# A hybrid decoder layer on one core: DVE, POOL and PE steps around the memory's projections in another order, and values as 512-column matmuls

## The chip, the core and the metric

The kernel runs on one core of a Trainium2 chip. Five engines work side by side and meet only at semaphores: PE (TensorE, matmuls), DVE (VectorE), ACT (ScalarE), POOL (GpSimd) and SP, which here issues every DMA. The metric is device time in microseconds (us) of one execution, as the median of several runs. A profile is of one execution.

## What is computed

One layer: token mixing by four head groups (S5, mLSTM, RWKV-7, MoBA attention), cross-attention into 256 memory tokens, and a SwiGLU feed-forward block, each between two RMS norms. 256 tokens, model width 1024, all in float32.

```python
proj = h @ w_in                                     # 256 x 1024 @ 1024 x 3080 (12 blocks of 256 columns, gates apart)
y = concat(s5_mixer(u), mlstm_mixer(p), rwkv7_mixer(p), moba_mixer(p))
x = x + post(rms_norm(y, per group) @ w_out)
q = rms_norm(x) @ wq;  k, v = split(rms_norm(mem) @ wkv)      # k and v: 256 x 1024 each
x = x + post(softmax(q k^T / 16) v @ wo)
gu = rms_norm(x) @ ffn_w_in                         # 1024 x 5632
x = x + post((silu(gu[:, :2816]) * gu[:, 2816:]) @ ffn_w_out)
```

`s5_mixer` is a complex linear recurrence over time. `rwkv7_mixer` inverts small triangular matrices (64 x 64 per head and half chunk) and then solves for `U`.

## The kernel before, in words

**Weights.** They arrive in slots of 2048 columns, two halves each, over two ring slots (three later). A weight product is done as three matmuls per tile (`mm3`, L396): ACT copies a half to a rounded type (the high part, `highs`, L172 of its block, the copy itself at L369), DVE subtracts to get the rest (`rests`, L375), and PE adds high x high, high x rest and rest x high. `high_part(i)` waits until the earlier half in the same buffer has been used by PE, `rest(i)` waits for high part i, PE waits for rest i (`wait_rest`), and SP's next load of a ring slot waits for both rests of its halves. In the feed-forward block POOL does every second rest. Halves 18 to 23 (`mb_q`, `mb_k`, `mb_v`) alternate between the buffers `wm` and `wk`; halves from 24 on (`H_WKV`, the memory's projections `wkv0` to `wkv5`) alternate between `wm` and a second buffer that lies over POOL's working memory, so ACT waits for `rotated_back` 2 before half 25 (L1312).

**Order.** Every engine's program is written out by hand and runs in that order, so what stands behind a wait on an engine waits too. All chains pass through eight PSUM banks: PE's `pe_open` waits until the bank's last user has evacuated it.

**The steps that matter here.**
- PE, L618 to L765: `rw_wag`, `rw_k`, ... , `mb_q`, `mb_k`, `mb_v` (weight products, 48 matmuls of 256 columns each), and between them the levels of the triangular inverse: `level_p(n)` (needs POOL's `level_mask(n)` and DVE's `level_update(n-1)`), ACT's `level_evac(n)`, `level_x(n)`, DVE's `level_update(n)`. After level 3 comes `ml_qk`, then `level_p(4)`, `wkv(0)`, `s5_out(1)`, `level_x(4)`, `ml_qk`, `level_p(5)`, `wkv(1)`.
- The S5 path, four quarters q: PE `s5_in(2q)`, `s5_in(2q+1)`; ACT `s5_driving`; POOL `rotate(q)` (six multiplies and adds, L1060 to L1067); DVE `scan(q)` (four scans, L1766 and L1767); POOL `rotate_back(q)` (four multiplies, L1076); PE `s5_out(q)`. POOL's order before: `rotate(0)`, masks 1, 2, 3, `rotate_back(0)`, `rotate(1)`, mask 4, `rotate_back(1)`, `rotate(2)`, mask 5, and so on.
- The memory: DVE multiplies the eight tiles of `mem_h` by its norm (L1807), ACT makes the high part `h_high` (L1306) once PE is through with the old one, DVE the rest `h_rest` (L1585), and `wkv(0)` starts.
- After `wkv(2)`: PE `mb_scores` 0 to 2, `s5_out(2)`, `corner_t` (the last corner of the inverse), `mb_scores(3)`, `solve_u(0)`; DVE `solve_rhs(0)`, `mb_biased` 0 to 2, `scan(3)`, a rest, `corner()` (L1802), `mb_biased(3)`, `solution(0)`. `solve_u(0)` needs `corner()`.
- The values `v` are four slots, `wkv4` to `wkv7`, as 48 matmuls of 256 columns each (L427); the first gate and up pair of the feed-forward block (`first_pair`, L923) likewise, 96 in all.

Of the kernel before, what the change touches and what calls it, by code (L numbers as in the profile page):

```python
# [7 lines left out]
ALU = mybir.AluOpType  # L8
# [78 lines left out]
def trunk_kernel(nc, x_t, x_rows, mem_t, consts_d, params_d, weights_d, gains_d, rel_scratch, out):  # L87
    ctx = ExitStack()
    with ctx:
# [233 lines left out]
        def split_half(i):  # L323
# [3 lines left out]
            if i < H_WKV:  # L327
                return w_mb[i % MID_BUFS]
# [63 lines left out]
        def _(pe):  # L392
# [46 lines left out]

            def split_token_major(first, tag, banks, act, order, last_kts, arrive, between=None, at_end=None):  # L440
# [34 lines left out]
            def wkv(i, b, parts=(0, 1)):  # L475
                if i < 4:
                    split_channel_major(S_WKV + i, f"wkv{i}", b, h_split, None if i else mem_arrives, parts)
                else:
                    split_values(S_WKV + i, f"wkv{i}", b, h_split, parts)
# [293 lines left out]
            wkv(2, 1)  # L773
            mb_scores(0, 7)
# [3 lines left out]
            corner_t(0, 4)  # L778
            corner_t(1, 6)
# [21 lines left out]
            wkv(4, 1, (0,))  # L801
            solve_u(1, 4)
            wkv(4, 1, (1,))
# [12 lines left out]
            for h in range(NH):  # L816
                mb_turn(h, (2, 0, 5, 7)[h])
            wkv(5, 1, (0,))
# [3 lines left out]
            o = pe_open(pe, "mean", 4)  # L822
            moved(pe, "rw_y")
            mm(o[:, :], const("pair_ones"), flat(Yrw)).then_inc(full[4], 1)
# [6 lines left out]
            wkv(5, 1, (1,))  # L831
# [3 lines left out]
            group_sumsq("gn_mb", 3, 7)  # L835
# [29 lines left out]
            split_values(S_V6, "wkv6", 4, h_split, (1,))  # L865
# [29 lines left out]
            moved(pe, "wkv7")  # L895
            for h in range(XH):
                o = v3(pe_open(pe, f"xo{h}", h)[:, :], T)
                moved(pe, f"xp{h}")
                for d in range(2):
# [23 lines left out]
            def first_pair(m, e, parts=(0, 1)):  # L923

                name = f"gu{m}"
                if e + parts[0] == 0:
                    pe_open(pe, name, 4 + m)
                o = bank[4 + m][:, 256 * e:256 * (e + 1)]
                for j in parts:
                    i = 2 * (S_FIN + e) + j  # L930
                    if m == 0:
                        wait_rest(pe, i)
                    if e == 0:
                        moved(pe, f"fft{2 * m + j}")
                    for k in range(4):
                        kt = 4 * j + k
                        last = mm3(o, [x[:, kt, m * P:(m + 1) * P] for x in h_split], [x[:, k, :] for x in split_half(i)],
                                   e + kt == 0, kt == KD - 1)
                    if m == 1 and e + j < 2:
                        used(last, i)  # L940
                if e + parts[-1] == 2:
                    last.then_inc(full[4 + m], 1)
                    if m == 1:
                        half_user[2 * S_FIN + 3] = name
# [86 lines left out]
        def _(pool):  # L1031
# [61 lines left out]
            level_mask(2)  # L1093
            level_mask(3)
            rotate_back(0)
# [15 lines left out]
        def _(act):  # L1111
# [55 lines left out]
            def wkv_evac(i):  # L1167
                project(f"wkv{i}", kx[:, 2 * i:2 * i + 2, :] if i < 4 else vx[:, :, (i - 4) * 256:(i - 3) * 256])
# [61 lines left out]
            for name, out_, b in (("rw_w", G, 0), ("rw_a", ab, 2)):  # L1230
# [3 lines left out]
                e.then_inc(free_of(name), 1)  # L1234
# [1059 lines left out]
```

## Time and profile before

| | |
|---|---|
| median of 3 runs | 509.06 us (508.49 to 510.1) |
| the profiled execution's own time | 507.5 us |
| its span, first to last instruction | 505.4 us |
| mean granted TensorE clock | 0.982 of full speed |
| PE busy | 483.3 us, 96% of the span |
| DVE, ACT, POOL busy | 375.7, 258.3, 166.1 us |

The span is what the trace covers; 2.1 us of the execution lie around it. Clock figures are shares of 2.4 GHz, so 0.50 is the lower level, 1.2 GHz. Where a row of the timeline ends in square brackets, the engine was idle for that long just before, and the name behind the arrow ended the wait.

### The profile page before, as it was taken

To read this page: it belongs to the slowest core of one execution; us is meant where nothing else is said; L and a number is where in the kernel's file an instruction comes from. 1 tells how busy PE (TensorE), PEld (TensorE's weight loads), DVE (VectorE), ACT (ScalarE), POOL (GpSimd) and SP (SyncE) were. 2 spreads that over 40 slices of the span, in tenths; PEclk is the share of its full clock that TensorE was granted. 3 is DMA by queue.
4 is the path that set the end of the run, shared out by engine and by line. 5 is a ranking of instruction groups with operands and counts; after the bars stand their busy time and mean duration, and the time that the engine had idled before them with its cause. 6 is when DMAs were issued, how large, how long until landed. Compare 5 with 4: busy or idle time off the path is not lost.

```text
span 505.4 us, 9070 instructions
## 1 busy us (share of the span) xinstructions
PE 483.3 (96%) x3770; PEld 438.9 (87%) x3770; DVE 375.7 (74%) x464; ACT 258.3 (51%) x419; POOL 166.1 (33%) x99
## 2 busy tenths in 40 slices
PE   6999899987799899999999999999999999999995
PEld 3999698967699689889999888999999999988884
DVE  3898999996478667689655656799999999962134
ACT  5778784414433145667845747544544444443432
POOL 0004517698956420000000000343344333443460
PEclk9999999979899799999999999999999999999999
DMA  7885238220222202535555260364555455545602
GB/s 261 347 313 182 84 97 320 85 84 1 84 86 84 83 6 103 227 127 207 209 177 199 84 249 10 122 244 167 178 199 206 168 183 208 194 155 190 219 19 83
DMA packets 12692, 78.96 MB, mean 156 GB/s; under 512 B 1483, under 2 KB 2156, under 8 KB 4076
## 3 DMA queue, kind: packets, MB, share of 16 engines
q1 hardware_dynamic: 12652, 78.38, 43.2%
q8 instruction: 30, 0.49, 0.4%
q14 instruction: 10, 0.08, 0.0%
HBM read 76.54 MB, written 1.84 MB: 155 GB/s over the span
## 4 chain that ended last, share of the span: by engine, by line
PE 80%; DVE 10%; ACT 3%; issue 3%; POOL 1%; DMA 1%; SPq 0%; DVEq 0%; ACTq 0%
PE bank L394 79%; DVE we_rest L375 3%; POOL arena L1076 1%; DMA kx<-x_t 1%; ACT we_high L369 1%; DVE bank L1592 1%; DVE arena L1774 1%; DVE arena L1767 1%; DVE arena L1766 1%; DVE wk_rest L375 0%; DVE arena L1645 0%; DVE arena L1662 0%; ACT h_high L1306 0%; ACT arena L1225 0%; PE bank L861 0%
## 5 line engine op out<-in xcount | busy, mean ns | idle before, releaser
L375 POOL TENSOR_TENSOR w_rest<-ring,w_high 128x1024 fp32r<-128x1024 f32 x20 | 48.4, 2420 | 199.2 <-ACT w_high L369 199.2
L394 PE MATMUL bank<-h_high,w_high 128*128 128x256 f32 x384 | 102.9, 283 | 0.0
L369 ACT ACTIVATE w_high<-ring 128x1024 fp32r<-128x1024 f32 x64 | 67.3, 1057 | 69.4 <-PE bank L394 69.3
L394 PE MATMUL bank<-h_rest,w_high 128*128 128x256 f32 x352 | 99.6, 283 | 0.0
L394 PE MATMUL bank<-h_high,w_rest 128*128 128x256 f32 x320 | 90.6, 283 | 0.0
L394 PEld LDWEIGHTS bank<-h_high,w_high 128*128 128x128 f32 x384 | 71.7, 192 | 0.4 <-issue 0.4
L375 DVE TENSOR_TENSOR w_rest<-ring,w_high 128x1024 fp32r<-128x1024 f32 x38 | 48.5, 1283 | 30.1 <-ACT w_high L369 30.1
L394 PEld LDWEIGHTS bank<-h_rest,w_high 128*128 128x128 f32 x352 | 67.6, 192 | 0.0
L394 PEld LDWEIGHTS bank<-h_high,w_rest 128*128 128x128 f32 x320 | 61.4, 192 | 0.0
L394 PE MATMUL bank<-arena 64*64 64x64 f32 (+7 forms) x768 | 46.3, 251 | 3.7 <-ACT arena L1119 1.6
L394 PEld LDWEIGHTS bank<-arena 64*64 64x64 f32 (+4 forms) x768 | 37.8, 143 | 12.5 <-issue 2.8
L369 ACT ACTIVATE w_high<-third_slot 128x1024 fp32r<-128x1024 f32 x30 | 31.3, 1055 | 27.0 <-PE bank L394 26.9
L394 PE MATMUL bank<-h_high,we_high 128*128 128x256 f32 x128 | 38.0, 297 | 3.5 <-DVE we_rest L375 3.4
L1562 DVE RECIPROCAL fft<-fft 128x512 f32<-128x512 f32 (+1 forms) x12 | 37.0, 3086 | 0.4
L394 PE MATMUL bank<-h_rest,we_high 128*128 128x256 f32 x128 | 37.3, 292 | 0.0
L394 PE MATMUL bank<-h_high,we_rest 128*128 128x256 f32 x128 | 37.2, 291 | 0.0
L375 DVE TENSOR_TENSOR w_rest<-third_slot,w_high 128x1024 fp32r<-128x1024 f32 x20 | 24.9, 1260 | 15.5 <-ACT w_high L369 15.4
L375 POOL TENSOR_TENSOR w_rest<-third_slot,w_high 128x1024 fp32r<-128x1024 f32 x10 | 24.1, 2411 | 32.5 <-ACT w_high L369 32.5
L394 PE MATMUL bank<-w_high,act_high 128*128 128x512 f32 x80 | 31.2, 390 | 0.0
L394 PE MATMUL bank<-w_rest,act_high 128*128 128x512 f32 x80 | 31.1, 389 | 0.0
L394 PE MATMUL bank<-w_high,act_rest 128*128 128x512 f32 x80 | 31.1, 389 | 0.0
L1076 POOL TENSOR_TENSOR arena<-arena 128x512 f32<-128x512 f32 x16 | 24.8, 1577 | 17.9 <-DVE arena L1767 17.9
(346 smaller groups left out, 1259.8 us busy)
## 6 DMA issues: line engine op xcount, KB each, us to landing
ring<-weights SPq DMA_DIRECT2D x49, 1024.0 KB, 4.8
third_slot<-weights SPq DMA_DIRECT2D x15, 1024.0 KB, 4.8
gain<-gains SPq DMA_DIRECT2D x3, 512.0 KB, 5.9
cst<-consts SPq DMA_DIRECT2D x1, 1216.0 KB, 7.3
par<-params SPq DMA_DIRECT2D x1, 1168.0 KB, 10.4
kx<-x_t SPq DMA_DIRECT2D x2, 512.0 KB, 5.8
ring<-weights SPq DMA_DIRECT2D x2, 512.0 KB, 6.7
vx<-mem_t SPq DMA_DIRECT2D x1, 1024.0 KB, 9.8
```

The source lines that it names most:

```text
L369: nc.scalar.activation(split_half(i)[0], raw_half(i), ACT.Copy).then_inc(S["w_high"], 1)
L375: e.tensor_tensor(rest_, raw_half(i), high.bitcast(F32), ALU.subtract).then_inc(rest_done(i)[0], 1)
L394: return nc.tensor.matmul(out_, lhsT, rhs, start=start, stop=stop, skip_group_check=True)
L1076: last = g.tensor_tensor(pr[:, x], a_, b_, ALU.mult)
L1562: return v.reciprocal(x, x)
L1592: v.tensor_tensor(o, o, copies(rstd_x[0:rows_], n), ALU.mult).then_inc(S["x_scaled"], 1)
L1766: v.tensor_tensor_scan(t1[:, i, :], decay, t1[:, i, :], 0.0, ALU.mult, ALU.add)
L1767: last = v.tensor_tensor_scan(t2[:, i, :], decay, t2[:, i, :], 0.0, ALU.mult, ALU.add)
L1774: v.tensor_tensor(v3(A[:, i, :], 256), v3(o[:, :], 256), copies(mask2, 2), ALU.mult).then_inc(free_of(f"A{i}"), 1)
```

## The change

It has five parts.

1. **Half 12 earlier.** ACT makes the high parts of halves 12 and 13 before its two sine instructions instead of after them; DVE does the rest of half 12 before the decay chain (L1688 to L1703) instead of after it.
2. **S5 and the memory's norm.** DVE does `scan(0)` before `rests(21)` and `level_update(1)`; POOL does `rotate_back(0)` before mask 3; the memory's norm moves from before `level_update(1)` to after `level_update(2)` and the rests of halves 22 and 23.
3. **First memory quarter in two parts.** Half 25 goes into the buffer `wk`, free after `mb_v`, so ACT's wait for `rotated_back` 2 moves behind `wkv0`'s evacuation. PE runs `ml_qk(0)`, the first half of `wkv(0)`, `ml_qk(1)`, `level_p(4)`, `s5_in(4)`, `s5_in(5)` (other banks), the second half of `wkv(0)`, `level_x(4)`, `s5_out(1)`. DVE's `scan(1)` moves behind `level_update(3)`, between the two `h_rest`.
4. **Corner ahead of scores.** PE's `corner_t` moves ahead of `mb_scores` 0 to 2; DVE's `scan(3)` and `corner()` ahead of `mb_biased` 0 to 2 and the rest.
5. **512 columns.** Values and the first gate and up pair are done as 512-column matmuls, half as many; the weights' layout in memory and some banks and evacuations follow.

```diff
-            if i < H_WKV:
+            if i < H_WKV or i == H_WKV + 1:
                 return w_mb[i % MID_BUFS]
...
+            def split_wide_values(halves, names, banks, act, parts):
...
+                    w = [flat(x) for x in split_half(i)]
+                    for m in range(2):
+                        for k in range(2):
+                            kt = 2 * j + k
+                            last = mm3(bank[banks[m]][:, :], [x[:, kt, m * P:(m + 1) * P] for x in act],
+                                       [x[:, 512 * k:512 * (k + 1)] for x in w], kt == 0, kt == KD - 1)
...
```

On PE:

```diff
             level_x(3, 1)
-            s5_in(4, 2)
-            s5_in(5, 1)
-
             ml_qk(0, 2)
+            wkv(0, 1, (0,))
             ml_qk(1, 0)
             level_p(4, 0, 4)
             level_p(4, 1, 6)
-            wkv(0, 1)
-            s5_out(1, 3)
+            s5_in(4, 5)
+            s5_in(5, 7)
+            wkv(0, 1, (1,))
             level_x(4, 0)
             level_x(4, 1)
+            s5_out(1, 3)
...
             wkv(2, 1)
+            corner_t(0, 4)
+            corner_t(1, 6)
             mb_scores(0, 7)
             mb_scores(1, 0)
             mb_scores(2, 2)
             s5_out(2, 3)
-            corner_t(0, 4)
-            corner_t(1, 6)
...
-            wkv(4, 1, (0,))
+            values_low(0)
             solve_u(1, 4)
-            wkv(4, 1, (1,))
+            values_low(1)
...
-            wkv(5, 1, (0,))
+            values_low(2)
...
-            wkv(5, 1, (1,))
+            values_low(3)
...
-                    split_values(S_V6, "wkv6", 4, h_split, (0,))
+                    values_high(0)
...
-            split_values(S_V6, "wkv6", 4, h_split, (1,))
+            values_high(1)
...
-                split_channel_major(S_WQ + i, f"q{i}", (5, 6, 4, 7)[i], ox_split, None if i else xat_arrives)
+                split_channel_major(S_WQ + i, f"q{i}", (0, 2, 6, 7)[i], ox_split, None if i else xat_arrives)
...
-                    split_values(S_V7, "wkv7", 5, h_split, (h // 2,))
+                    values_high(2 + h // 2)
...
-            first_pair(0, 0)
-            first_pair(0, 1, (0,))
+            first_pair(0, (0, 1, 2))
             turn_block(1)
-            first_pair(0, 1, (1,))
-            first_pair(1, 0)
-            first_pair(1, 1)
+            first_pair(0, (3,))
+            first_pair(1, (0, 1, 2, 3))
```

On POOL:

```diff
             level_mask(2)
+            rotate_back(0)
             level_mask(3)
-            rotate_back(0)
```

On ACT:

```diff
+            highs(14)
             act.wait_ge(S["sincos"], 1)
             a.activation(cos, cos, ACT.Sin, bias=const("half_pi"), scale=-TAU).then_inc(S["sincos"], 1)
             a.activation(sin, sin, ACT.Sin, scale=TAU).then_inc(S["sincos"], 1)
             a.preload_act_table_set(LN_EXP)
-            highs(14)
...
-            project_values("mb_v", mbv)
+            highs(H_WKV + 1)
             act.wait_ge(S["mem_ready"], 1)
+            wait_full(act, "mb_v")
             for j in range(2):
                 ks = slice(4 * j, 4 * j + 4)
                 a.activation(h_split[0][:, ks, :], mem_h[:, ks, :], ACT.Copy).then_inc(S["h_high"], 1)
+            project_values("mb_v", mbv)
+            highs(H_WKV + 2)
...
-            s5_driving(4)
-            s5_driving(5)
-            act.wait_ge(S["rotated_back"], 2)
-            highs(H_WKV + 2)
...
                 wkv_evac(i)
+                if i == 0:
+                    act.wait_ge(S["rotated_back"], 2)
...
             level_evac(4)
+            s5_driving(4)
+            s5_driving(5)
             wkv_done(0)
```

On DVE (`H_MID` is 18, `H_WKV` is 24):

```diff
             project_scaled("s5_u", s5u)
+            rests(13)
             moved(dve, "rw_w")
...
-            dve.wait_ge(S["rstd_m"], 1)
-            for k in range(KD):
-                last = v.scalar_tensor_tensor(mem_h[:, k, :], mem_h[:, k, :], prm("norm_mem")[:, k:k + 1], rstd_m,
-                                              ALU.mult, ALU.mult)
-            last.then_inc(S["mem_ready"], 1)
-
+            scan(0)
             rests(H_MID + 3)
             level_update(1)
             rests(H_MID + 4)
-            scan(0)
...
             level_update(2)
             rests(H_MID + 6)
+            dve.wait_ge(S["rstd_m"], 1)
+            for k in range(KD):
+                last = v.scalar_tensor_tensor(mem_h[:, k, :], mem_h[:, k, :], prm("norm_mem")[:, k:k + 1], rstd_m,
+                                              ALU.mult, ALU.mult)
+            last.then_inc(S["mem_ready"], 1)
...
+            rests(H_WKV + 1)
+            h_rest(2, mem_h)
+            level_update(3)
             scan(1)
-
-            level_update(3)
-            for j in range(2):
-                h_rest(2 + j, mem_h)
+            h_rest(3, mem_h)
...
+            rests(H_WKV + 2)
             ml_weight(0)
...
             solve_rhs(0)
+            scan(3)
+            corner()
             mb_biased(0)
             mb_biased(1)
             mb_biased(2)
-            scan(3)
             rests(H_WKV + 8)
-            corner()
             mb_biased(3)
```

## Rows read from the trace of the kernel before

**Rows 1.** Page, part 1: busy time, share and instructions of each engine.
```profile
PE 483.3 (96%) x3770; PEld 438.9 (87%) x3770; DVE 375.7 (74%) x464; ACT 258.3 (51%) x419; POOL 166.1 (33%) x99
```
**Rows 2.** Waits of PE: waited for, us in total, times, longest.
```profile
PE bank L394 <- issue: 4.0, 1, 4.0
...
PE bank L394 <- ACT arena L1119: 1.6, 1, 1.6
PE bank L394 <- DVE arena L1802: 1.5, 1, 1.5
PE bank L394 <- ACT fft L1498: 0.6, 1, 0.6
```
**Rows 3.** Windows: bounds, length, busy (PE, PEld, DVE, ACT, POOL), clock, DMA.
```profile
103.00:120.40 17.40, 16.12 (x172) 13.68 (x172) 13.70 (x26) 3.24 (x8) 15.28 (x10) 0.80 0.18 61
120.40:141.10 20.70, 15.06 (x186) 13.04 (x186) 11.80 (x14) 8.23 (x11) 17.73 (x12) 0.92 0.15 53
163.00:184.20 21.20, 19.66 (x148) 14.93 (x148) 13.80 (x29) 6.62 (x20) 8.74 (x6) 0.84 0.14 51
209.00:505.40 296.40, 290.54 (x1946) 268.61 (x1945) 212.82 (x200) 152.51 (x243) 75.84 (x31) 1.00 0.45 162
```
**Rows 4.** Windows, the same columns: four short stretches at the lower clock.
```profile
105.00:108.00 3.00, 3.00 (x22) 1.52 (x20) 3.00 (x7) 0.06 (x1) 3.00 (x2) 0.50 0.00 0
112.00:114.50 2.50, 2.50 (x13) 2.50 (x13) 0.92 (x4) 0.00 (x0) 2.42 (x3) 0.50 0.37 157
129.00:132.00 3.00, 2.83 (x13) 2.86 (x14) 2.28 (x2) 0.13 (x1) 2.92 (x2) 0.50 0.02 5
170.00:176.00 6.00, 6.00 (x30) 5.06 (x30) 2.85 (x6) 0.70 (x3) 4.20 (x4) 0.50 0.47 175
```
**Rows 5.** Timeline of PE: start, duration, line, operation, count, idle before and releaser.
```profile
53.87 0.35 PE L394 MATMUL bank<-h_high,we_high 128*128 128x256 f32 x1 [1.66 <-DVE we_rest L375]
54.06 0.28 PE L394 MATMUL bank<-h_rest,we_high 128*128 128x256 f32 x1
...
55.98 0.28 PE L394 MATMUL bank<-h_high,we_rest 128*128 128x256 f32 x1
...
104.28 0.69 PE L394 MATMUL bank<-arena,par 128*32 128x256 f32 x4 [1.91 <-POOL arena L1076]
...
169.82 3.27 PE L394 MATMUL bank<-arena 64*64 64x64 f32 x16 [1.54 <-DVE arena L1802]
...
189.71 2.12 PE L394 MATMUL bank<-arena 64*64 64x64 f32 x16
...
454.68 0.39 PE L394 MATMUL bank<-w_rest,act_high 128*128 128x512 f32 x1
...
455.82 0.39 PE L394 MATMUL bank<-w_high,act_high 128*128 128x512 f32 x1
```
**Rows 6.** Chain of waits around 76 us: start, us, what ran or was waited for.
```profile
76.67 0.95 issue
```
**Rows 7.** Timeline of DVE: memory's norm, a row scan, first scan of quarter 1.
```profile
86.72 3.24 DVE L1807 SCALAR_TENSOR_TENSOR vx<-vx,par,arena 128x256 f32<-128x256 f32 x8
...
98.36 1.67 DVE L1822 TENSOR_TENSOR_SCAN arena<-cst,arena 4x256 f32<-4x256 f32 x1
...
116.29 1.11 DVE L1766 TENSOR_TENSOR_SCAN arena<-small,arena 128x256 f32<-128x256 f32 x1 [3.37 <-POOL arena L1067]
```
**Rows 8.** Timeline of POOL: rotate(1), rotate_back(1), rotate(2), mask 5.
```profile
105.71 5.35 POOL L1061 TENSOR_TENSOR arena<-arena 128x512 f32<-128x512 f32 x1
111.14 1.28 POOL L1063 TENSOR_TENSOR arena<-arena 128x512 f32<-128x512 f32 x1
...
119.63 6.92 POOL L1076 TENSOR_TENSOR arena<-arena 128x512 f32<-128x512 f32 x4 [1.79 <-DVE arena L1767]
126.72 1.27 POOL L1060 TENSOR_TENSOR arena<-arena 128x512 f32<-128x512 f32 x1 [0.17 <-POOL arena L1076]
...
137.22 1.24 POOL L1086 TENSOR_TENSOR arena<-arena,cst 128x256 f32<-128x256 f32 x2
```

More of the change, by code:

```diff
@@ L438, in split_values, with values_low, values_high @@
                     used(last, i, name if j else None)
+            def split_wide_values(halves, names, banks, act, parts):
+                if 0 in parts:
+                    for name, b in zip(names, banks):
+                        pe_open(pe, name, b)
+                for j in parts:
+                    i = halves[j]
+                    wait_rest(pe, i)
+                    w = [flat(x) for x in split_half(i)]
[4 more added lines that the diff above has]
+                                       [x[:, 512 * k:512 * (k + 1)] for x in w], kt == 0, kt == KD - 1)
+                        if j == 3:
+                            last.then_inc(full[banks[m]], 1)
+                    if j < 3:
+                        used(last, i)
+                    else:
+                        half_user[i] = names[1]
+            def values_low(*parts):
+                split_wide_values([H_WKV + 8 + j for j in range(4)], ("wkv4", "wkv5"), (1, 7), h_split, parts)
+            def values_high(*parts):
+                split_wide_values([2 * S_V6, 2 * S_V6 + 1, H_V7, H_V7 + 1], ("wkv6", "wkv7"), (4, 5), h_split, parts)
             def split_token_major(first, tag, banks, act, order, last_kts, arrive, between=None, at_end=None):
@@ L475, in wkv @@
             def wkv(i, b, parts=(0, 1)):
[L476 to L479, printed above, removed]
+                split_channel_major(S_WKV + i, f"wkv{i}", b, h_split, None if i else mem_arrives, parts)
             def s5_in(i, b):
@@ L898, in _ @@
                 moved(pe, f"xp{h}")
+                if h % 2 == 0:
+                    moved(pe, f"wkv{h + 4}")
+                    moved(pe, f"wkv{h + 5}")
                 for d in range(2):
@@ L921, in _, with first_pair @@
                               at_end=lambda: turn_block(0))
[L923 to L928, printed above, removed]
+            def first_pair(m, parts):
+                if 0 in parts:
+                    pe_open(pe, f"gu{m}", 4 + m)
                 for j in parts:
-                    i = 2 * (S_FIN + e) + j
+                    i = H_FIN + j
                     if m == 0:
                         wait_rest(pe, i)
[L933 to L939, printed above, removed]
+                    if j % 2 == 0:
+                        moved(pe, f"fft{2 * m + j // 2}")
+                    w = [flat(x) for x in split_half(i)]
+                    for k in range(2):
+                        kt = 2 * j + k
+                        last = mm3(bank[4 + m][:, :], [x[:, kt, m * P:(m + 1) * P] for x in h_split],
+                                   [x[:, 512 * k:512 * (k + 1)] for x in w], kt == 0, kt == KD - 1)
+                    if m == 1 and j < 3:
                         used(last, i)
-                if e + parts[-1] == 2:
+                if 3 in parts:
                     last.then_inc(full[4 + m], 1)
                     if m == 1:
-                        half_user[2 * S_FIN + 3] = name
+                        half_user[H_FIN + 3] = f"gu{m}"
             def turn_first_pair():
@@ L1167, in wkv_evac, with values_evac @@
             def wkv_evac(i):
-                project(f"wkv{i}", kx[:, 2 * i:2 * i + 2, :] if i < 4 else vx[:, :, (i - 4) * 256:(i - 3) * 256])
+                project(f"wkv{i}", kx[:, 2 * i:2 * i + 2, :])
+            def values_evac(i):
+                o = wait_full(act, f"wkv{i}")
+                c0 = 512 * ((i - 4) // 2)
+                a.activation(vx[:, i % 2, c0:c0 + 512], o[:, :], ACT.Copy).then_inc(free_of(f"wkv{i}"), 1)
             split = [0]
@@ L2254, in _weight_slots, with wide_columns_of @@
     parts = [columns_of(w[:, first[n]:first[n] + 256]) for n in W_IN_ORDER]
+    def wide_columns_of(w):
+        return w.reshape(2, 4, P, 512).transpose(0, 2, 1, 3).reshape(2, P, SLOT)
     def rows_of(w):
```

30 lines of the change are left out of this document (16 added, 14 removed).

## The prediction, made before any run of the change

> **What bounds the kernel now.** I read the page's first part first: PE is busy for 96% of the span [rows 1], so the time is PE's, and there are three ways to gain: take out PE's gaps, give it back its clock, or give it less to do. The windows then show where it is not both busy and at full clock. From 209 us to the end it works nearly without a gap at clock 1.00; three stretches before that are different: 103.0 to 120.4 (1.3 us idle, clock 0.80), 120.4 to 141.1 (5.6 us idle, 0.92) and 163.0 to 184.2 (1.5 us idle, 0.84) [rows 3]. I set the bounds of the second: 120.4 is where `level_x(3)` ends, 141.1 where `level_p(5)` begins. PE's waits name the gaps: 1.66 us for the rest of half 12 and 1.91 us for `rotate_back(0)` (L1076) [rows 5]; 1.6 us for an evacuation and 4.0 us without a named releaser, which is `wkv(0)` waiting for half 24 (its copy stood on ACT behind `rotated_back` 2); 1.5 us for `corner()` (L1802) [rows 2]. Around three of them the clock fell to 0.50: at 105 to 108 and 129 to 132, and for 6 us from 170 on; once, at 112 to 114.5, no idle time stands just before it, only matmuls of four rows [rows 4].
>
> **Half 12 earlier.** Removed: a gap of 1.66 us at 53.87 [rows 5]. Nothing is added: the same copy and the same subtraction stand elsewhere in their queues. Behind the moved subtraction on DVE stand the decay chain and POOL's constants, but DVE's sum up to half 13's rest is the same. What is late next is DVE itself, which runs without a break from there to the masks of `A`; it gives time back only where it waited for PE, 0.95 us ahead of scaling `ml_o` [rows 6]. So 1.0 us, with bounds 0 and 1.66.
>
> **`scan(0)` ahead.** The norm's eight instructions (3.24 us from 86.72) leave the place ahead of `scan(0)` [rows 7]. Taking for the scan the dear 3.34 us of quarter 1 (116.29 [rows 7] to the release at 119.63 [rows 8]) and 6.92 us for the four products of `rotate_back` [rows 8], the quarter is ready by 86.7 - 1.0 + 3.3 + 6.9 = 95.9, or 97 with POOL's mask 2 in between. PE comes to `s5_out(0)` at 104.28 - 1.91 - 1.0 = 101.4, so the gap of 1.91 us [rows 5] is gone, with four us to spare. The low clock that began with it (105 to 108, 3.0 us at half speed [rows 4]) should go too: 1.5 us. Sum 3.4 us, bounds 1.9 and 3.4. The second fall, at 112 to 114.5, I leave as it is (0; at best 1.25 us, half of its 2.5).
>
> The norm now stands behind the rests of halves 22 and 23, ahead of the products that `ml_qk` needs and in the middle of POOL's `rotate(1)`. It is done some 5 us before ACT can use it, since `h_high` has to wait for the end of `mb_v`. That cover hides its 3.24 us; without it they would be paid in full. POOL pays something: while DVE ran two rests and a third long product without a break, one POOL multiply took 5.35 us instead of 1.28 [rows 8]. The norm makes such a stretch longer; `rotate(1)` then ends at about 113, still ahead of `scan(1)`.
>
> **The memory's first quarter.** This is the part that I trust least. The 5.6 us of idle time go from where they are: half 24 is ready when `mb_v` ends, and `wkv(0)` no longer waits for POOL. But `scan(1)` now stands behind `level_update(3)` and a 1.2 us `h_rest`, where before it ran as soon as `rotate(1)` was done, and behind it hangs a chain without slack: `scan(1)`, `rotate_back(1)`, `rotate(2)`, mask 5, `level_p(5)`. From the end of `level_x(3)`: 1.6 us of `h_rest` and updates, 2.4 us of scan (less than 3.34, as POOL stands idle then; my estimate), 6.9 us for `rotate_back(1)`, 10.2 us for `rotate(2)` (10.5 us before, from 126.72 to 137.22), 0.6 us for mask 5's first half [rows 8]: 21.7 us. Before, the same stretch took 20.7 us [rows 3]. So I put the part at a loss of 1.0 us: PE's gap moves from ahead of `wkv(0)` to ahead of `level_p(5)`. Bounds: if no POOL instruction is held, its ten take 10 x 1.28 = 12.8 us [rows 8] instead of 17.1, and the updates 0.4 us, together 16.2, a gain of 4.5; if the scan takes 3.34 and `rotate(2)` 10.5, 22.9, a loss of 2.2. Queued behind the waits: on ACT half 27 and `level_evac(5)` behind `rotated_back` 2; on DVE `ml_weight(2)`, `(3)` and half 28's rest behind `scan(2)`; all of them feed PE only after `level_p(5)`. On SP slot 14 waits for half 25's rest, which comes earlier than before.
>
> **Corner ahead of scores.** `corner_t` and `corner()` pass scores that nobody needs before `solve_u(0)` has run. DVE's 2.4 us of `scan(3)` and the corner then run beside PE's scores and `s5_out(2)`. The gap of 1.54 us goes; `solve_u(0)` took 3.27 us at the low clock, and `solve_u(1)` takes 2.12 us at full clock [rows 5], 1.15 us; the 3.0 us of `wkv(3)` up to 176 lay at half speed too [rows 4], 1.5 us. Sum 4.2 us, bounds 1.5 (the clock falls all the same, as this stretch is all small matmuls) and 4.2.
>
> **512 columns.** At full clock a 256-column matmul comes every 0.120 us (54.06 to 55.98, 17 of them) and a 512-column one every 0.228 us (454.68 to 455.82, 6 of them) [rows 5], so each pair that becomes one saves 12 ns. There are 96 pairs in the values and 48 in `first_pair`: 1.7 us. Eighteen of the 48 stand ahead of a wait for `diag` (0.6 us [rows 2]) that would only grow, so 1.5 us. Evacuations and banks move by less than their slack; the values that are copied later are needed after the softmax only. Lower bound 0.3. The Trainium skill (TensorE: Matmul & The Clock Gate, section Back-to-back issue gap) gives a single matmul's gap as its columns at 2.4 GHz plus 2.5 ns. By that a pair saves 2.5 ns, and 144 pairs 0.4 us instead of 1.7; the sum would be some 1.1 us less. The rows above show 12 ns, and I go by them.
>
> **The sum.** 1.0 + 3.4 - 1.0 + 4.2 + 1.5 = 9.1 us. Against the profiled execution's own 507.5 us that is 498.4. The median of the runs shown is 1.6 us above that execution, so 509.06 - 9.1 = 500.0 us. Its own range, when the mechanisms are right and only sizes are off, is 497 to 503.
>
> **The rivals.**
> - POOL isn't held, and the chain to `level_p(5)` is short: 5.5 us more gain, 494.5. For it: after 111 us, with DVE off SBUF, POOL's multiplies took 1.28 us each [rows 8]. Against it: DVE's `h_rest`, two or three rests and a scan fall into the same stretch. Chance 0.18.
> - The clock stays low around `s5_out(0)` and the corner although the idle time is gone: 1.5 + 2.65 us less, 504.1. For it: the fall at 112 had no idle time ahead of it [rows 4], and both places are all small matmuls. Against it: `s5_out(2)` and the scores around 164 ran at full clock up to the gap. Chance 0.18.
> - DVE is the one that is held: `rotate(1)` and the norm alternate. A scan of four rows took 1.67 us [rows 7] while POOL ran, so DVE can lose. With four POOL multiplies between norm instructions DVE is 4 x 1.28 = 5.1 us late, and `scan(1)` and the chain behind it with it: 505.1. Against it: the 5.35 us row, where DVE won. The Trainium skill (SBUF — State Buffer, section Who interferes with whom) says that a DVE instruction with two SBUF inputs and a POOL instruction that reads SBUF exclude each other, and that whoever issues first blocks the other. By that rule both outcomes are possible, and so this rival has a chance of its own, 0.09.
> - Slower: on the chain from `scan(1)` to mask 5, ten POOL multiplies, three or more are held as the one at 105.71, each 5.35 - 1.28 = 4.07 us [rows 8]. Three make 12.2 us, 512.2. It decides from the third: the sum's 9.1 us and the 1.5 us of 0.3% make 2.6 such rows. Against it: a hold of that size needs an unbroken DVE stretch of 4 us, and DVE has hardly one there. Chance 0.06.
> - The gaps return elsewhere in the same size, because DVE or ACT and not the order was the limit: 508 to 510. Chance 0.06.
>
> **How the numbers follow.** The forecast has the remaining 0.43. Faster by over 0.3%, about what a measurement of this kernel can tell from no change (1.5 us): 0.43 + 0.18 + 0.18 + 0.09 = 0.88; same 0.06; slower 0.06. The range 494 to 505.5 takes in the forecast and the three rivals beside it, and with them the bounds of the unknown costs.
>
> **What the profile would show.** Right: no wait of PE at half 12; none for L1076; none for L1802, and clock 1.00 from 163 us on, counted without the shift; `wkv(0)`'s first half straight behind `ml_qk(0)`; and a new gap of PE for POOL's L1086 (mask 5) ahead of `level_p(5)`, of 4 to 7 us. If that gap is missing, the first rival holds; if the DVE rows of the norm last over 1 us each, the third. PE's instructions fall by 144. Wrong would be a wait in the values' stretch (190 to 210 us, or 240 to 290), or a later arrival of half 25.

## The result, and the profile after

The changed kernel takes 505.07 us (median of 5 runs, 503.84 to 505.87) beside 508.49 us for the kernel before (5 runs, 507.5 to 510.1). The ratio is 0.9931 with a 95% interval of 0.9904 to 0.9958: faster by 0.7%, 3.4 us, where 9.1 us were forecast. The profiled execution of after took 505.81 us with a span of 503.8 us, so the two traces differ by 1.6 us only: the one of before lies at the low end of its runs, the one of after at the high end of its own. What follows accounts for these 1.6 us; verdicts on single parts go by the medians of the runs. The two executions also start differently: `mem_sumsq`, PE's work shortly ahead of half 12, begins at 50.76 us before and at 51.16 after, and PE was late by as much at 22.32 and 22.72 us already, where the change has moved nothing yet.

First the page's line of busy time, then PE's waits in the changed kernel (waited for, us in total, times, longest), to be held against [rows 1, 2].

```profile
PE 481.3 (96%) x3626; PEld 431.0 (86%) x3626; DVE 378.0 (75%) x464; ACT 258.9 (51%) x419; POOL 163.3 (32%) x99
```
```profile
PE bank L394 <- issue: 6.6, 1, 6.6
...
PE bank L394 <- DVE h_rest L1615: 1.4, 1, 1.4
...
PE bank L394 <- POOL arena L1099: 0.5, 1, 0.5
```

PE has its 144 instructions less. The waits for half 12, for `rotate_back(0)` (L1076), for `s5_driving` and for `corner()` are gone. In their place stand one wait of 6.6 us without a named releaser, several of about 0.8 to 1.4 us for DVE, and one of 0.5 us for `rotate_back(1)` (L1099). The timeline of PE shows where (start, duration, line, operation, count, idle before and releaser).

```profile
70.28 0.39 PE L394 MATMUL bank<-h_high,we_high 128*128 128x256 f32 x1 [0.82 <-DVE arena L1675]
79.09 1.13 PE L394 MATMUL bank<-arena 64*128 64x256 f32 x5 [0.77 <-DVE arena L1805]
102.45 0.63 PE L394 MATMUL bank<-arena,par 128*32 128x256 f32 x4
117.78 0.92 PE L394 MATMUL bank<-arena 64*128 64x256 f32 x4 [0.84 <-DVE arena L1877]
120.13 0.36 PE L394 MATMUL bank<-h_high,wm_high 128*128 128x256 f32 x1 [1.44 <-DVE h_rest L1615]
141.23 2.10 PE L394 MATMUL bank<-arena 64*64 64x64 f32 x32 [6.62 <-issue]
```

`s5_out(0)` (102.45) waits for nothing any more. The 6.62 us stand ahead of `level_p(5)` (141.23), where the prediction expected 4 to 7 us; POOL's row at 140.49 below is the mask 5 that it waits for. Set beside each other, the two traces give this account, each point being the start or the end of the same work on PE:

| PE's work | before | after | lead of after | this stretch | predicted |
|---|---|---|---|---|---|
| start of `mem_sumsq` | 50.76 | 51.16 | -0.4 | -0.4 | |
| start of `mb_q` | 83.06 | 83.21 | -0.15 | +0.25 | +1.0 |
| end of `level_x(3)` | 120.38 | 116.93 | 3.45 | +3.6 | +3.4 |
| start of `level_p(5)` | 141.06 | 141.23 | -0.2 | -3.6 | -1.0 |
| end of `wkv(1)` | 148.15 | 150.62 | -2.5 | -2.3 | 0 |
| end of `wkv(2)` | 163.00 | 166.97 | -4.0 | -1.5 | 0 |
| end of `wkv(3)`'s first half | 177.62 | 177.36 | 0.3 | +4.2 | +4.2 |
| start of the feed-forward's second product | 439.92 | 438.34 | 1.6 | +1.3 | +1.5 |

So the corner, `scan(0)` and the 512 columns gave what was forecast, `scan(0)` with a share of clock that the last section comes back to. The memory's first quarter lost 3.6 us instead of 1.0, a further 3.8 us went behind it, and half 12 gave 0.25 us instead of 1.0. Rows of DVE, POOL and ACT from that stretch:

```profile
106.71 7.09 DVE L1861 SCALAR_TENSOR_TENSOR vx<-vx,par,arena 128x256 f32<-128x256 f32 x8
...
121.23 0.68 DVE L1797 TENSOR_TENSOR_SCAN arena<-small,arena 128x256 f32<-128x256 f32 x1
...
103.68 4.23 POOL L1087 TENSOR_TENSOR arena<-arena 128x512 f32<-128x512 f32 x1
107.99 1.35 POOL L1089 TENSOR_TENSOR arena<-arena 128x512 f32<-128x512 f32 x1
109.30 1.47 POOL L1090 TENSOR_TENSOR arena<-arena 128x512 f32<-128x512 f32 x1
...
123.74 8.03 POOL L1099 TENSOR_TENSOR arena<-arena 128x512 f32<-128x512 f32 x4 [11.40 <-DVE arena L1798]
...
140.49 1.62 POOL L1109 TENSOR_TENSOR arena<-arena,cst 128x256 f32<-128x256 f32 x2
...
115.02 2.00 ACT L1335 ACTIVATE h_high<-vx 128x1024 fp32r<-128x1024 f32 x2 [2.05 <-PE bank L394]
```

The memory's norm (L1861) lasts from 106.71 to 113.80, 7.1 us, where it took 3.24 us before [rows 7]. `scan(1)` starts at 121.23, 4.3 us behind `level_x(3)`. Both traces answer with the durations of the eight instructions (count: least, median and largest ns; first and last start), the one of before first:

```profile
L1807 DVE SCALAR_TENSOR_TENSOR vx<-vx,par,arena x8: 472/472/473, 86.7 to 89.5; 128x256 f32<-128x256 f32 x8
```
```profile
L1861 DVE SCALAR_TENSOR_TENSOR vx<-vx,par,arena x8: 466/856/1505, 106.7 to 113.3; 128x256 f32<-128x256 f32 x8
```

The same instruction on the same operands takes up to three times as long at its new place. POOL's `rotate(1)` and mask 4 run there; at the old place POOL was idle. The two engines take turns: each of the norm's first five instructions ends 0.27 to 0.28 us behind the end of one POOL instruction (L1087, L1089, L1090 and the two of mask 4), and the last three, with POOL idle, take 0.47 us each.

And the windows of after from 117 us on (columns as in [rows 3]), then two of the kernel before:

```profile
117.00:141.20 24.20, 14.87 (x184) 12.41 (x185) 15.46 (x24) 7.51 (x12) 17.14 (x12) 0.97 0.26 88
141.20:151.00 9.80, 9.77 (x84) 9.51 (x86) 4.75 (x7) 2.17 (x4) 5.93 (x5) 0.74 0.01 2
151.00:163.00 12.00, 12.00 (x150) 10.68 (x147) 9.09 (x10) 3.77 (x8) 8.82 (x6) 0.88 0.25 89
163.00:184.20 21.20, 21.20 (x182) 16.78 (x181) 16.60 (x32) 7.68 (x21) 9.13 (x6) 0.99 0.15 51
```
```profile
141.20:151.00 9.80, 9.80 (x150) 9.23 (x150) 6.44 (x11) 4.34 (x7) 6.16 (x5) 1.00 0.31 107
151.00:163.00 12.00, 12.00 (x118) 10.90 (x114) 10.50 (x11) 2.65 (x5) 8.68 (x6) 1.00 0.25 89
```

PE is busy from 141.2 to 163, but at a mean clock of 0.74 and then 0.88; before, it had 1.00 in both stretches. The corner's stretch is now at 0.99 instead of 0.84 [rows 3].

### The profile page after: what moved, and what is told of

Same layout as the page of the kernel before. It is cut to its first block, busy times and chain, and to the rows that moved or that the text cites. A ratio compares the mean times of both kernels' runs of the same rounds, so it can differ in the third digit from the quotient of the medians.

```text
span 503.8 us, 8784 instructions
## 1 busy us (share of the span) xinstructions
PE 481.3 (96%) x3626; PEld 431.0 (86%) x3626; DVE 378.0 (75%) x464; ACT 258.9 (51%) x419; POOL 163.3 (32%) x99
## 4 chain that ended last, share of the span: by engine, by line
PE 71%; DVE 3%; issue 2%; POOL 2%; ACT 1%; DVEq 0%
PE bank L394 69%; POOL arena L1099 2%; DVE vx L1861 1%; PE bank L916 0%; PE bank L885 0%; DVE arena L1876 0%; PE bank L607 0%; DVE arena L1797 0%; DVE arena L1798 0%; DVE arena L1867 0%; DVE h_rest L1615 0%; DVE wm_rest L375 0%; DVE arena L1877 0%; ACT w_high L369 0%; ACT px L1458 0%
## 5 line engine op out<-in xcount | busy, mean ns | idle before, releaser
L394 PE MATMUL bank<-h_high,w_high 128*128 128x256 f32 x368 | 99.8, 283 | 0.0
L394 PE MATMUL bank<-h_rest,w_high 128*128 128x256 f32 x344 | 97.3, 283 | 0.0
L394 PEld LDWEIGHTS bank<-h_high,w_high 128*128 128x128 f32 x368 | 69.1, 192 | 0.5 <-issue 0.4
L394 PEld LDWEIGHTS bank<-h_rest,w_high 128*128 128x128 f32 x344 | 66.0, 192 | 0.0
L394 PEld LDWEIGHTS bank<-arena 64*64 64x64 f32 (+4 forms) x768 | 38.0, 144 | 17.3 <-issue 10.2
L1099 POOL TENSOR_TENSOR arena<-arena 128x512 f32<-128x512 f32 x16 | 25.5, 1619 | 22.5 <-DVE arena L1798 13.2
```

Of the source, the lines that this page charges most:

```text
L394: return nc.tensor.matmul(out_, lhsT, rhs, start=start, stop=stop, skip_group_check=True)
L1099: last = g.tensor_tensor(pr[:, x], a_, b_, ALU.mult)
```

## Experiments: the parts alone

All times are medians; the kernel before stood at 508.5 to 509.2 us beside these runs, and each ratio is against it.

**Part 5 alone** (values and first pair as 512 columns):

```diff
-            wkv(4, 1, (0,))
+            values_low(0)
...
-            first_pair(0, 0)
-            first_pair(0, 1, (0,))
+            first_pair(0, (0, 1, 2))
```

> The kernel before with part 5 alone. The prediction, by 12 ns a pair: 1.5 us faster, 507.0. By the 2.5 ns a matmul of the Trainium skill (TensorE: Matmul & The Clock Gate, section Back-to-back issue gap): 0.4 us, 508.1. The traces of before and after show 1.3 us behind 186 us.

Measured: 507.05 us, 0.9976 (0.9960 to 0.9992), 1.2 us. From the first value half to the feed-forward's second product this trace needs 252.05 us and the one of before 253.36, 1.3 us less. In PE's timeline of the changed kernel the pitch can be read directly:

```profile
187.64 0.40 PE L394 MATMUL bank<-wm_high,h_rest 128*128 128x512 f32 x1
...
189.01 0.39 PE L394 MATMUL bank<-wm_high,h_rest 128*128 128x512 f32 x1
```

Six steps in 1.37 us are 0.228 us each, as read before [rows 5]. The measured 12 ns a pair decide. The estimate from the 2.5 ns a matmul of the Trainium skill (TensorE: Matmul & The Clock Gate, section Back-to-back issue gap) gave 0.4 us, just at the edge of the interval.

**Part 4 alone** (corner ahead of scores):

```diff
+            corner_t(0, 4)
+            corner_t(1, 6)
             mb_scores(0, 7)
...
             solve_rhs(0)
+            scan(3)
+            corner()
             mb_biased(0)
```

> The kernel before with part 4 alone. The prediction: 4.2 us faster, 504.3 (gap of 1.5 us, and 2.65 us of half clock). Rival (the clock falls all the same): 507.0.

Measured: 503.97 us, 0.9918 (0.9902 to 0.9934), 4.2 us. The window of that stretch in this run (columns as in [rows 3]):

```profile
163.00:184.00 21.00, 21.00 (x179) 16.45 (x178) 17.76 (x33) 8.10 (x23) 9.28 (x6) 1.00 0.16 51
```

PE has no idle time in it and full clock, where before it had 1.5 us of idle time and 0.84 [rows 3].

**Part 1 alone** (half 12 earlier):

```diff
             project_scaled("s5_u", s5u)
+            rests(13)
             moved(dve, "rw_w")
```

> The kernel before with part 1 alone. The prediction: 1.0 us faster, 507.5. Rival (read from the trace of after: the 1.66 us come back as PE's wait for DVE at L1675 and in DVE's masks of the inverse, which end at the same time): no change, 508.5.

Measured: 507.97 us, 0.9987 (0.9971 to 1.0002). The interval holds both answers; the traces speak for the rival, but not wholly. PE's gap at half 12 is gone, and in PE's timeline two others have grown:

```profile
69.71 0.39 PE L394 MATMUL bank<-h_high,we_high 128*128 128x256 f32 x1 [0.82 <-DVE arena L1645]
78.52 1.72 PE L394 MATMUL bank<-arena 64*128 64x256 f32 x9 [0.76 <-DVE arena L1775]
```

The second was 0.31 us before, the first was not there. DVE does the same work up to those masks and ends hardly earlier. From `mem_sumsq` to `mb_q` PE needs 32.28 to 32.30 us in the six traces without part 1 and 32.01 to 32.04 us in the ten with it: part 1 is worth 0.27 us there, as much as the one break that DVE had on the way (0.24 us at 59.96 us in the trace of before, waiting for PE). Runs of the same mean clock agree that something is left: with part 1 they take 509.16 us on average against 509.87 at 0.975, and 507.44 against 507.77 at 0.985.

**`scan(0)` and `rotate_back(0)` ahead, the norm directly behind `scan(0)`** (half of part 2):

```diff
+            scan(0)
             dve.wait_ge(S["rstd_m"], 1)
...
-            scan(0)
```

> The kernel before with `scan(0)` ahead of half 20's rest and `rotate_back(0)` ahead of mask 3, the norm directly behind `scan(0)` and not moved further. The prediction: the gap of 1.91 us and 1.5 us of half clock go, 3.4 us: 505.1. Rival (the clock falls all the same, being a matter of the small matmuls there): 506.6. A second rival, that the 3.4 us end up in the wait ahead of `wkv(0)`, which hangs on POOL's `rotate_back(1)`: 508.5.

Measured: 506.63 us, 0.9970 (0.9952 to 0.9988). The gap of 1.91 us is gone, but at this place the norm meets `rotate_back(0)`, and PE waits for `level_update(1)`, which stands behind the norm. The norm's eight durations in this run, and PE's timeline:

```profile
L1808 DVE SCALAR_TENSOR_TENSOR vx<-vx,par,arena x8: 456/1171/1494, 88.1 to 94.7; 128x256 f32<-128x256 f32 x8
```
```profile
97.98 1.97 PE L394 MATMUL bank<-arena 64*64 64x64 f32 x32 [5.76 <-DVE arena L1795]
```

None of the expected answers foresaw this wait; that the median fell on the rival's 506.6 us is luck. The profiled execution, with 508.67 us, lies at the upper end of its runs. The norm is slow here too, beside POOL's multiplies.

**Part 3 alone** (first memory quarter in two parts, `scan(1)` behind `level_update(3)`):

```diff
-            scan(1)
-
+            rests(H_WKV + 1)
+            h_rest(2, mem_h)
             level_update(3)
-            for j in range(2):
-                h_rest(2 + j, mem_h)
+            scan(1)
+            h_rest(3, mem_h)
```

> The kernel before with part 3 alone (first memory quarter in two parts, half 25 in the free buffer, `scan(1)` behind `level_update(3)`); the norm stays early. The prediction's own working gives a loss of 1.0 us: 509.5. If the half clock behind the new gap is charged too, 2.4 us more: 512. If it is the norm's new place (part 2) that made the gap so long, part 3 alone shows a gap of 3 to 4 us ahead of `level_p(5)` instead of 6.6, and DVE's norm at 3.2 us.

Measured: 507.51 us, 0.9979 (0.9965 to 0.9994), 1.1 us faster and not slower. The norm stands at its old place here and takes 0.47 us an instruction. Its durations, and PE's timeline at `level_p(5)`:

```profile
L1810 DVE SCALAR_TENSOR_TENSOR vx<-vx,par,arena x8: 470/472/473, 86.8 to 89.5; 128x256 f32<-128x256 f32 x8
```
```profile
139.37 0.90 PE L394 MATMUL bank<-arena 64*64 64x64 f32 x12 [6.16 <-issue]
```

From the end of `level_x(3)` at 117.31 to `level_p(5)` at 139.37 are 22.1 us; the prediction's chain gave 21.7, the changed kernel needs 24.3. The gap is long all the same, since PE comes earlier too; the answer that expected 3 to 4 us was wrong. So the gap belongs to part 3's order, and the extra 2.2 us do not.

By these ratios the gains alone (0.7, 1.5, 4.2, 1.2 and 1.1 us of 508.9, the second without the norm's further move) add up to 8.7 us, near the forecast of 9.1. That is luck in part: `scan(0)` gave half of its 3.4 us and part 3 a gain in place of its loss. Together they gave 3.4: the loss is in how they meet.

## Experiments: where the parts meet

**Without part 3**, everything else as changed:

```diff
-            h_rest(2, mem_h)
-            level_update(3)
             scan(1)
-            h_rest(3, mem_h)
+            level_update(3)
+            for j in range(2):
+                h_rest(2 + j, mem_h)
```

> The changed kernel without part 3 (first memory quarter as before, `scan(1)` ahead of `level_update(3)`); the norm stays at its new place. If part 3's order made the loss (level 3 to level 5 took 24.3 us instead of 20.7, and 2.4 us of half clock follow), this gives 499 to 500, the sum of the other four parts. If the norm's new place made it: `scan(1)` starts 1.3 us later than before although PE is 3.5 us earlier, the stretch is 24 us long here too, and the time is 503 to 505.

Measured: 504.35 us, 0.9908 (0.9887 to 0.9930), within the second answer. The wait ahead of `wkv(0)`, 4.0 us before [rows 2], has grown in this run's timeline of PE:

```profile
128.94 0.55 PE L394 MATMUL bank<-h_high,wm_high 128*128 128x256 f32 x1 [7.56 <-DVE wm_rest L375]
```

`scan(1)`, and with it `rotated_back` 2, on which half 24 hangs in the old order, are late against PE. Leaving part 3 out gives back 0.7 us of the 5 to 6 that are missing: its order alone isn't what made the loss.

**The norm back at its early place**, the rest as changed:

```diff
             scan(0)
+            dve.wait_ge(S["rstd_m"], 1)
+            for k in range(KD):
...
             rests(H_MID + 3)
```

> The changed kernel with the memory's norm back in its old place, right behind `scan(0)`. Theory C (the norm's eight products, 3.24 us before and 7.1 us now, are slowed by POOL's `rotate(1)`, and that makes DVE late at `level_update(3)` and `scan(1)`): `scan(1)` starts 2.7 us earlier against the end of `level_x(3)`, the gap ahead of `level_p(5)` falls from 6.6 to some 4, the waits of 0.84 and 1.44 us ahead of it go: 505.1 - 2.7 = 502.4 us. Rival D (the order `level_update(3)` before `scan(1)` alone costs it, and DVE would have waited there in any case): 504.5 to 505.5.

Measured: 508.35 us, 0.9975 (0.9956 to 0.9993), by the medians 3.3 us slower than the change. Both answers were wrong: the norm was not freed but met `rotate_back(0)` instead (8.0 us from 89.14 to 97.16), and PE waited. The norm's durations, and the timeline of POOL and PE:

```profile
L1839 DVE SCALAR_TENSOR_TENSOR vx<-vx,par,arena x8: 454/1168/1487, 89.1 to 95.7; 128x256 f32<-128x256 f32 x8
```
```profile
91.23 5.65 POOL L1099 TENSOR_TENSOR arena<-arena 128x512 f32<-128x512 f32 x4
...
99.02 1.23 PE L394 MATMUL bank<-arena 64*64 64x64 f32 x18 [5.74 <-DVE arena L1826]
```

The four products of `rotate_back(0)` took 5.65 us there, and 6.92 us are what `rotate_back(1)` took before [rows 8]: here DVE loses and POOL hardly does.

**The norm later**, behind the rows of `m_row`, where POOL is nearly through:

```diff
                 last.then_inc(free_of(f"m_row{m}"), 1)
+            dve.wait_ge(S["rstd_m"], 1)
+            for k in range(KD):
...
             rests(H_WKV + 1)
```

> The changed kernel with the memory's norm behind the eight rows of `m_row`, where POOL is through with `rotate(1)` and mask 4 (it stood idle from 112.3 to 123.7 us). Theory C (two-input SBUF work of DVE and POOL hold each other: the norm took 7.1 us beside `rotate(1)`, and 8.0 us beside `rotate_back(0)` in the run with the norm early): the norm takes under 4.5 us again, `scan(1)` starts 2.6 us earlier, at 1.6 us behind the end of `level_x(3)`, and `level_p(5)` comes 2.6 us earlier: 505.1 - 2.6 = 502.5. Rival D (DVE's total up to `scan(1)` is what counts, wherever the norm stands): no change, 505.

Measured: 500.97 us, 0.9856 (0.9831 to 0.9880), 4.1 us less than the change. The timeline of DVE and PE in this run, and its windows:

```profile
110.39 4.85 DVE L1876 SCALAR_TENSOR_TENSOR vx<-vx,par,arena 128x256 f32<-128x256 f32 x8
...
118.83 0.68 DVE L1797 TENSOR_TENSOR_SCAN arena<-small,arena 128x256 f32<-128x256 f32 x1
...
138.68 1.56 PE L394 MATMUL bank<-arena 64*64 64x64 f32 x22 [6.18 <-issue]
```
```profile
141.20:151.00 9.80, 9.80 (x130) 9.10 (x130) 4.80 (x9) 3.58 (x5) 6.12 (x5) 0.96 0.01 2
151.00:163.00 12.00, 12.00 (x120) 11.10 (x115) 10.54 (x11) 3.53 (x7) 7.76 (x6) 1.00 0.26 89
```

`level_p(5)` comes 2.55 us earlier, as worked out (2.6), and 22.0 us behind `level_x(3)`, against the prediction's 21.7. The other part of the gain is clock: 0.96 and 1.00 in the two stretches where the changed kernel had 0.74 and 0.88. Moving eight instructions by a few microseconds brings the kernel to within 1 us of the forecast.

**POOL held back, the norm unmoved.** Moving the norm changes DVE's order too; this run takes POOL away and leaves DVE alone:

```diff
             level_mask(3)
+            pool.wait_ge(S["mem_ready"], 1)
             rotate(1)
```

> The changed kernel with POOL waiting for the end of the memory's norm before `rotate(1)`; DVE's order and the norm's place stay as the change has them. Theory C (POOL's multiplies slow the norm): the norm takes 3.2 to 3.3 us instead of 7.1 and ends at about 110; `rotate(1)` runs from there to 118, mask 4 to 120, `scan(1)` starts at about 118.6 and `level_p(5)` some 2 us earlier: 501 to 503 us. Rival F (something else at that place slows the norm, such as a transfer into SBUF or DVE's own `vx` operand): the norm takes 7 us again, `rotate(1)` starts at 114 and ends at 122, and the time is 505.5 to 508.

Measured: 502.63 us, 0.9884 (0.9863 to 0.9906), 2.4 us less than the change although `rotate(1)` starts nine microseconds later. The norm's durations, and POOL's timeline:

```profile
L1862 DVE SCALAR_TENSOR_TENSOR vx<-vx,par,arena x8: 476/477/478, 105.0 to 107.8; 128x256 f32<-128x256 f32 x8
```
```profile
108.38 2.19 POOL L1083 TENSOR_TENSOR arena<-arena 128x512 f32<-128x512 f32 x1 [9.11 <-DVE vx L1862]
```

The norm takes 3.25 us again, each of its instructions 0.477 us. That settles it: POOL's work lengthens the norm, and without it nothing at that place does.

**`scan(1)` ahead of `level_update(3)`**, the norm as changed:

```diff
+            scan(1)
             rests(H_WKV + 1)
             h_rest(2, mem_h)
             level_update(3)
-            scan(1)
```

> The changed kernel with `scan(1)` ahead of half 24's rest, the first `h_rest` and `level_update(3)`, the norm left where the change put it. Theory D (the order costs it): `scan(1)` starts at about 117.6 instead of 121.2 us, mask 5 and `level_p(5)` come 3.6 us earlier, and the 2.4 us by which `wkv(0)`'s first half is later vanish in PE's gap: 505.1 - 3.6 = 501.5 us. Rival E (the gap is bound by PE's own later `s5_in(4)` and ACT's evacuation of it, on which `rotate(2)` waits): some 1 us gain, 504.

Measured: 505.67 us, 0.9938 (0.9920 to 0.9956), no gain, nearer to E than to D and short of both. `scan(1)` did start at 117.54, but in the timelines of PE and POOL the wait only changed places:

```profile
122.36 0.55 PE L394 MATMUL bank<-h_high,wm_high 128*128 128x256 f32 x1 [3.77 <-DVE h_rest L1615]
...
141.51 0.68 PE L394 MATMUL bank<-arena 64*64 64x64 f32 x16 [3.85 <-issue]
...
120.05 8.99 POOL L1099 TENSOR_TENSOR arena<-arena 128x512 f32<-128x512 f32 x4 [7.82 <-DVE arena L1798]
131.18 1.30 POOL L1083 TENSOR_TENSOR arena<-arena 128x512 f32<-128x512 f32 x1 [2.14 <-ACT arena L1142]
```

PE waits 3.77 us for `h_rest`, its `s5_in(4)` and ACT's evacuation come later by that, and POOL's `rotate(2)` waits for the evacuation.

## Experiments: mask 5, and a faster version

**Mask 5 ahead of `rotate_back(1)`:**

```diff
             level_mask(4)
+            level_mask(5)
             rotate_back(1)
             rotate(2)
-            level_mask(5)
```

> The changed kernel with one POOL step moved: mask 5 ahead of `rotate_back(1)` instead of behind `rotate(2)`. Theory A (the loss sits in POOL's chain to mask 5): PE's gap of 6.62 us ahead of `level_p(5)` goes, and with it the half clock that follows it (level 5 and the first half of `wkv(1)` took 2.4 us more than before): 505.1 - 6.6 - 2.4 = 496 us, or 498.5 if the clock falls all the same. Rival B (DVE or ACT is late there anyway, with `level_update(4)` and half 26): the gap only gets another releaser, 504 to 505.5.

Measured: 500.76 us, 0.9844 (0.9821 to 0.9868), 4.3 us less than the change, half of what A gave. The gap of 6.62 us is gone; in the timelines of POOL and PE two others have come:

```profile
124.03 2.23 POOL L1109 TENSOR_TENSOR arena<-arena,cst 128x256 f32<-128x256 f32 x2 [12.46 <-PE bank L394]
...
132.24 0.63 PE L394 MATMUL bank<-arena,par 128*32 128x256 f32 x4 [1.70 <-POOL arena L1099]
144.06 2.44 PE L394 MATMUL bank<-arena,par 32*128 32x256 f32 x8 [2.02 <-DVE arena L1890]
```

The mask waits for `level_p(4)` and holds `rotate_back(1)` up; and `s5_in(7)` waits for `ml_weight(3)` (L1890), which stands behind `scan(2)` on DVE.

**Mask 5 between `rotate_back(1)` and `rotate(2)`:**

```diff
             rotate_back(1)
+            level_mask(5)
             rotate(2)
-            level_mask(5)
```

> The changed kernel with POOL's order `rotate_back(1)`, mask 5, `rotate(2)`; the earlier run with mask 5 ahead of `rotate_back(1)` held that one up by 2.5 us. Theory A: no gap ahead of `level_p(5)`, as PE comes there at 134.6 and the mask is done at 133; 1.7 us ahead of `s5_out(1)` fall to 0.5; the wait of 2 us for `ml_weight(3)`, which stands behind `scan(2)`, stays or grows to 3: 500 us. If the half clock behind that wait goes too: 498.

Measured: 501.08 us, 0.9850 (0.9829 to 0.9870). The wait for `rotate_back(1)` is 0.5 us, the one for L1890 has grown to 3.1 us: the two orders come out the same, and the next bound is DVE's order.

**Three moves together:** the norm behind `m_row`, mask 5 between, and

```diff
-            scan(2)
             ml_weight(2)
             ml_weight(3)
+            scan(2)
```

> The changed kernel with three moves: the norm behind `m_row`, mask 5 between `rotate_back(1)` and `rotate(2)`, `ml_weight(2)` and `(3)` ahead of `scan(2)`. By theories A and C no gap over 1 us stays between 117 and 163 us: 505.1 less 6.6 (gap at `level_p(5)`), 2.3 (two gaps ahead of `wkv(0)`), 0.5 and 2.4 to 3.9 of half clock: 490 to 493.5. If the half clock comes without a gap, as at 160 in the changed kernel: 496.

Measured: 494.84 us, 0.9730 (0.9708 to 0.9751): 2.7% faster than the kernel before, 10 us faster than the change. Windows of this run:

```profile
117.00:141.20 24.20, 23.20 (x301) 20.30 (x301) 16.56 (x25) 11.25 (x18) 17.66 (x12) 1.00 0.26 88
141.00:147.00 6.00, 6.00 (x98) 5.10 (x94) 5.96 (x9) 0.97 (x3) 5.53 (x3) 1.00 0.02 4
147.00:163.00 16.00, 16.00 (x127) 13.48 (x125) 14.07 (x20) 4.58 (x8) 12.90 (x11) 0.89 0.19 66
```

Of 24.2 us PE is idle for 1.0, where the changed kernel had it idle for 9.3. From 148 on the clock is low once more, without a gap before it.

**The same without part 1:**

```diff
-            rests(13)
             moved(dve, "rw_w")
```

> The fastest kernel so far (norm behind `m_row`, mask 5 ahead of `rotate(2)`, two `ml_weight` ahead of `scan(2)`; 494.8 us) without part 1. If the 1.66 us of half 12 come through now that the later gaps are gone (the prediction's step): 496. If DVE is the limit up to the masks of the inverse, so that they return at L1675 and in the masks (read from the trace of after): 494.8, no change.

Measured: 496.18 us, 0.9756 (0.9732 to 0.9780). The intervals of the two overlap, so by the medians part 1's share stays open, between nothing and some 3 us. This run's trace had full clock where the one with part 1 had not. At the same mean clock of 0.999 the two runs with part 1 took 494.2 us and the two without it 494.8, so a few tenths of a microsecond are part 1's, and the rest is clock.

## Why the prediction was right or wrong, point by point

- **What bounds the kernel:** right. Every gain and loss above is one of PE's waits, its clock or (512 columns) its work; DVE, ACT and POOL count through them.
- **Half 12, 1.0 us:** mis-sized, 0.27 us as far as `mb_q`. The gap went and came back as 0.82 us at L1675 and 0.46 us more at the masks. The step that failed is that DVE would give time back where it waited, 0.95 us ahead of scaling `ml_o` [rows 6]. DVE did not wait there. Its own timeline in the trace of before, with POOL's beside it:

```profile
75.79 1.90 DVE L1756 SCALAR_TENSOR_TENSOR arena<-arena,par 128x256 f32<-128x256 f32 x2
...
76.02 1.39 POOL L1060 TENSOR_TENSOR arena<-arena 128x512 f32<-128x512 f32 x1 [11.56 <-DVE wk_rest L375]
```

The first of the two instructions takes 0.48 us, the second 1.50 us, from 76.19 to 77.69, and ends 0.28 us behind POOL's multiply. So the 0.95 us were not slack but an instruction of the norm's kind and size beside POOL, with the same mark as later the norm's: what sank the forecast could be read in the trace of before.

- **`scan(0)`, 3.4 us:** right in size, 3.6. The 1.9 us of the gap are certain. The rest is clock, and the last section shows that this is not tied to the gap.
- **The norm's cover:** this step failed, and with it the forecast. It said that POOL would lose, with `rotate(1)` ending at 113 and the norm done 5 us ahead of its use. POOL's `rotate(1)` ended at 110.8, and the norm took 7.1 us instead of 3.24: DVE lost. The cover was also looked for on the wrong engine. ACT's `h_high` was not held up: it began at 115.02, released by PE at the end of `mb_v`, 1.2 us behind the norm. But on DVE the eight rows of `m_row`, half 24's rest, the first `h_rest`, `level_update(3)` and `scan(1)` stand behind the norm, and these were late. That is the third rival. Its price of 5.1 us compares with 3.9 us that DVE lost, of which 2.6 reached `level_p(5)`; its sign, rows of over 1 us each, holds for three of the eight. That its 505.1 us was the time that came is luck: the rest of the loss is clock behind the gap and half 12's smaller gain, which it did not price. The row of 5.35 us [rows 8] was taken as evidence that DVE wins; it comes from instructions of 1.2 us each in a row, and the norm's are of 0.47 us. The Trainium skill (SBUF — State Buffer, section Who interferes with whom) has the two exclude each other with the first to issue blocking the other; the norm's 0.47 to 1.5 us beside POOL and 0.477 us without it agree with the exclusion. What decides who loses more is not shown.
- **The memory's chain, 21.7 us:** right without that: 22.0 and 22.1 us with the norm elsewhere, 24.3 with it. Its terms were less right than their sum: with the norm late `rotate_back(1)` took 7.9 us instead of 6.9 and `rotate(2)` 8.6 instead of 10.2, and the two errors nearly cancel. The gap of 4 to 7 us ahead of `level_p(5)` came at 6.62.
- **What the new gap costs behind it:** a term that was missing. The prediction credited each gap removed with the half clock behind it and charged none for the gap it foresaw. `level_p(5)` and `wkv(1)` took 9.4 us instead of 7.1. In the six traces with a gap of 3.8 to 6.6 us just ahead of them they took 8.5 to 9.9 us, and in the ten without one 7.1. Why the clock fell once more ahead of `wkv(2)`, another 1.5 us, stays open.
- **Corner, 4.2 us, and 512 columns, 1.5 us:** right, 4.2 and 1.3. The first rival (POOL not held) and the second (low clock at `s5_out(0)` and the corner) did not come about. What the first rival called DVE off SBUF were the rows of `m_row`, up to 112.9 us, with one operand in PSUM; POOL's multiply beside them took 1.28 us. The fall of the clock that the prediction left as it is, at 112 to 114.5, did: in the changed kernel the clock is 0.64 from 108 to 111 us and 0.79 from 111 to 114, with no idle time ahead of it.

## What to carry to other kernels

Price a moved step at the place where it goes, with the rows of the engine that works beside it there: eight instructions of 0.47 us became 7.1 us beside POOL's multiplies, and a place a few microseconds later was worth 4.1 us. Look in the old trace for an instruction of the same kind that already ran beside such work, before calling a stretch slack. Charge a new gap on PE as you credit an old one, with the clock behind it (here 1.4 to 2.8 us). And on a queue in order, put what the bounding engine needs first: one mask ahead of six multiplies gave 4 us.

## What the hardware showed unexpectedly

The granted clock falls in some executions and not in others where PE does the same work. Windows from 103 to 116 us, first of the kernel before, then of part 3 alone:

```profile
103.00:116.00 13.00, 11.72 (x88) 9.48 (x89) 9.59 (x19) 1.25 (x4) 12.67 (x7) 0.74 0.23 81
```
```profile
103.00:116.00 13.00, 11.70 (x132) 10.16 (x134) 10.85 (x20) 2.92 (x6) 12.68 (x7) 1.00 0.23 82
```

Up to there PE's instructions and the gap of 1.9 us are the same in both; one has part of the stretch at 1.2 GHz, the other all of it at 2.4 GHz. `level_x(3)` ends at 120.4 us in the one and at 117.3 in the other. Executions of one and the same kernel differ too: the kernel before, in the 74 runs beside these experiments, has mean clocks from 0.975 to 0.985 and takes from 507.2 to 510.4 us. Part 3 alone therefore looks better, and the change's 3.6 us for `scan(0)` less certain, than their waits say. What decides it, and why the clock fell ahead of `wkv(2)` in the changed kernel and not with the norm moved, stays open. At one place the answer was steady: the low clock around the corner, from 169 to 177, is there in each of the five traces without part 4 and in none of the eleven with it.
